# Row norms spread on chip by a 32x32 transpose instead of through DRAM, and sixteen empty matmuls ahead of the first values step

## The diff under test

The rows of x are now loaded one token of each block per partition, so that rstd comes out with one token per partition, and the store to DRAM and both loads from it are gone. VectorE transposes rstd, read with a stride of zero 32 times over, in 32x32 blocks into a part of `sum1`, so that each group of 32 partitions holds 128 of the tokens on all its partitions. Sixteen copies of 32 partitions x 128 elements, eight on VectorE and eight on ScalarE, bring these parts to all four groups of `rstd_rows`. ScalarE does its eight ahead of the high parts of steps 5 and 6 of x; VectorE transposes and copies ahead of their low parts. The tile of x and the weights of step 4 are loaded ahead of the last rows of x, and they are split ahead of the last square. Sixteen matmuls of 128x128 from two constant squares go to TensorE ahead of values step 0, into a bank that step 0 then starts anew.

```diff
--- before.py
+++ after.py
@@ -71,6 +71,9 @@
 OUT_HALVES = 2 * OUT_CHUNKS
 ROW_HALVES = 2 * TT
 OUT_SLOTS = 4
+QUADRANT = 32
+WARM_UP = 16
+QUADRANTS = P // QUADRANT
 
 
 def step_of(u, p):
@@ -111,8 +114,6 @@
         def sem(name):
             return ctx.enter_context(nc.semaphore(name))
 
-        rstd_dram = nc.dram_tensor("rstd_dram", (SEQ,), F32, kind="Internal").ap()
-
         with ExitStack() as early:
             fill = sb("fill", [P, P], scope=early)
         a_hi = sb("a_hi", [P, PRODUCTS * OPERAND], F32R)
@@ -133,7 +134,6 @@
         neg_tri = sb("neg_tri", [P, P], F32R)
         neg_ones = sb("neg_ones", [P, P], F32R)
         rstd_col = sb("rstd_col", [P, TT])
-        rstd_by_four = sb("rstd_by_four", [P, TT])
         ss_col = sb("ss_col", [P, TT])
         ms_col = sb("ms_col", [P, TT])
         neg_half = sb("neg_half", [P, 1])
@@ -232,9 +232,8 @@
         squared = sem("squared")
         ms_ready = sem("ms_ready")
         rstd_ready = sem("rstd_ready")
-        rstd_sent = sem("rstd_sent")
+        rstd_turned = sem("rstd_turned")
         rstd_spread = sem("rstd_spread")
-        rstd_col_loaded = sem("rstd_col_loaded")
         hn_done = sem("hn_done")
         a_summed = sem("a_summed")
         a_hi_done = sem("a_hi_done")
@@ -292,6 +291,16 @@
         final_done = sem("final_done")
 
         POOL_CONSTS = 4
+
+
+
+        def turned_part(q):
+            return sum1[q * QUADRANT:(q + 1) * QUADRANT, 0:P].rearrange("p (s t) -> p s t", s=TT)
+
+        def rstd_part(to, q):
+            return rstd_rows[to * QUADRANT:(to + 1) * QUADRANT, :].rearrange(
+                "p (s q t) -> p s q t", s=TT, q=QUADRANTS)[:, :, q, :]
+
         FINAL_PIECES = 2
 
         def final_pieces(s):
@@ -349,11 +358,8 @@
                 k = V_ORDER[i]
                 sp.dma_start(mix_tile(k), xT[:, k * SEQ:(k + 1) * SEQ]).then_inc(x_loaded[i], 16)
 
-
-            by_four = x.rearrange("t (q s) d -> (t q) s d", s=TT)
-
             def load_x_rows(s):
-                sp.dma_start(x_rows[:, s * D:(s + 1) * D], by_four[:, s, :]).then_inc(x_rows_loaded[s], 16)
+                sp.dma_start(x_rows[:, s * D:(s + 1) * D], x[s]).then_inc(x_rows_loaded[s], 16)
 
             def v_weights(i):
                 k = V_ORDER[i]
@@ -375,8 +381,10 @@
                 load_x(i)
                 load_v(i)
                 load_x_rows(i - 1)
+            load_x(4)
+            load_v(4)
             load_x_rows(3)
-            for i in (4, 5, 6):
+            for i in (5, 6):
                 load_x(i)
                 load_v(i)
             sp.dma_start(pool_scale_col[:, :], pool_scale).then_inc(scale_loaded, 16)
@@ -524,24 +532,19 @@
                 x_hi_of(i)
                 w_hi_of(i)
                 square_of(i - 1)
-            square_of(3)
             x_hi_of(4)
             w_hi_of(4)
+            square_of(3)
             for i in range(2, V_STEPS):
-                if i == 3:
-                    act.wait_ge(rstd_ready, 1)
-                    act.dma_start(rstd_dram.rearrange("(p s) -> p s", s=TT),
-                                  rstd_by_four[:, :]).then_inc(rstd_sent, 16)
+                if i == 2:
+                    act.wait_ge(rstd_turned, 1)
+                    for to in (2, 3):
+                        for q in range(QUADRANTS):
+                            act.activation(rstd_part(to, q), turned_part(q), ACT.Copy).then_inc(rstd_spread, 1)
                 if i + 3 < V_STEPS:
                     x_hi_of(i + 3)
                 if i > 2:
                     w_hi_of(i + 2)
-                if i == 3:
-                    act.wait_ge(rstd_sent, 16)
-                    act.dma_start(rstd_rows[:, :],
-                                  rstd_dram.partition_broadcast(P)).then_inc(rstd_spread, 16)
-                    act.dma_start(rstd_col[:, :], rstd_dram.rearrange("(s p) -> p s", p=P),
-                                  allow_slow_non_contiguous=True).then_inc(rstd_col_loaded, 16)
                 q, part = (i - 4) // 3, (i - 4) % 3
                 if i >= 4:
                     if part == 0:
@@ -551,7 +554,6 @@
                         a_hi_of(q, S2)
                     if part == 2:
                         if i == V_STEPS - 1:
-                            act.wait_ge(rstd_col_loaded, 16)
                             v_drain(0, 0)
                             v_drain(0, 1)
                         for op in (S4, S3, A12, A22):
@@ -843,7 +845,7 @@
             def hn_of(q):
 
                 if q == 0:
-                    dve.wait_ge(rstd_spread, 16)
+                    dve.wait_ge(rstd_spread, QUADRANTS * QUADRANTS)
                 for k in (2 * q, 2 * q + 1, KH + 2 * q, KH + 2 * q + 1):
                     dve.scalar_tensor_tensor(mix_tile(k), mix_tile(k), pre_gain_col[:, k:k + 1],
                                              rstd_rows[:, :], ALU.mult, ALU.mult).then_inc(hn_done, 1)
@@ -900,11 +902,18 @@
                         dve.tensor_scalar(count_fix[:, g * MAX_WINDOW:(g + 1) * MAX_WINDOW],
                                           positions[:, :], float(w), 1.0, ALU.mult,
                                           ALU.max).then_inc(vec_const, 1)
+            x_lo_of(4)
+            w_lo_of(4)
             dve.wait_ge(squared, TT)
             dve.tensor_scalar(ms_col[:, :], ss_col[:, :], 1.0 / D, EPS, ALU.mult,
                               ALU.add).then_inc(ms_ready, 1)
-            x_lo_of(4)
-            w_lo_of(4)
+            dve.wait_ge(rstd_ready, 1)
+            dve.transpose(sum1[:, 0:P].rearrange("p (s t) -> p s t", s=TT),
+                          rstd_col[:, :].unsqueeze(2).to_broadcast([P, TT, QUADRANT])).then_inc(rstd_turned, 1)
+            dve.wait_ge(rstd_turned, 1)
+            for to in (0, 1):
+                for q in range(QUADRANTS):
+                    dve.tensor_copy(rstd_part(to, q), turned_part(q)).then_inc(rstd_spread, 1)
             for i in range(2, V_STEPS):
                 if i + 3 < V_STEPS:
                     x_lo_of(i + 3)
@@ -1209,7 +1218,7 @@
                                pattern=[[-1, P]], channel_multiplier=1).then_inc(pool_const, 1)
             pool.wait_ge(ms_ready, 1)
             pool.wait_ge(vec_const, 1)
-            pool.tensor_tensor(rstd_by_four[:, :], ms_col[:, :], neg_half[:, 0:1].to_broadcast([P, TT]),
+            pool.tensor_tensor(rstd_col[:, :], ms_col[:, :], neg_half[:, 0:1].to_broadcast([P, TT]),
                                ALU.pow).then_inc(rstd_ready, 1)
 
             def mask(done):
@@ -1295,6 +1304,11 @@
                             mm.then_inc(v_rows_done, 1)
                 mm.then_inc(step_done, 1)
 
+
+            pe.wait_ge(pool_const, POOL_CONSTS)
+            for n in range(WARM_UP):
+                pe.matmul(bank(V_BANK[0][0])[:, 0:P], neg_ones[:, :], neg_tri[:, :], start=n == 0,
+                          stop=n == WARM_UP - 1, skip_group_check=True)
             for i in range(V_STEPS):
                 values_step(i)
 
```

## The computation

```python
def _rmsnorm(x, gain):
    x32 = x.astype(jnp.float32)
    y = x32 * lax.rsqrt(jnp.mean(x32 * x32, axis=-1, keepdims=True) + EPS)
    return (y * gain.astype(jnp.float32)).astype(x.dtype)

def reference(x, pre_norm_gain, w_in, w_pool, pool_scale, w_out, post_norm_gain):
    ...
    hn = _rmsnorm(h, pre_norm_gain[layer])
    proj = jnp.einsum('bsd,de->bse', hn, w_in[layer])         # 2048 x 6144
    q, k, v, g_a, u_b, g_b = jnp.split(proj, split_at, axis=-1)
    y_a = _stick_breaking(heads(q), heads(k), heads(v))       # 8 heads of 128
    y_a = y_a.transpose(0, 2, 1, 3).reshape(b, s, D_SB) * jax.nn.silu(g_a)
    y_b = _multiscale_pool(u_b, w_pool[layer], pool_scale[layer]) * jax.nn.silu(g_b)
    mix = jnp.concatenate([y_a, y_b], axis=-1)
    out = jnp.einsum('bse,ed->bsd', mix, w_out[layer])
    return h + _rmsnorm(out, post_norm_gain[layer])
```

## Where the time went without the edit

| | |
|---|---|
| time, median of 3 runs (lowest to highest) | 754.19 us (754.01 to 757.17) |
| time of the profiled execution, its span | 756.16 us, 754.4 us |
| TensorE (PE) busy | 736.1 us, 98% of the span |
| VectorE (DVE), ScalarE (ACT), GpSimd (POOL) busy | 481.5, 389.9, 62.4 us |
| first real matmul starts at | 5.26 us |
| DMA share, mean of the engines, 10 to 30 us | 1.01 to 1.06 |
| PE busy from 30 to 40, and from 40 to 60 us | 9.41, 18.16 us |
| PE busy from 60 to 100 us | 40.00 us |
| PE busy from 100 to 110, and from 110 to 120 us | 7.79, 8.67 us |

### Profiler output for the unedited kernel

One profiled execution on the slowest core, in us unless ns is written; L12 is line 12 of the kernel. 1 busy time (PEld: TensorE's weight loads), 2 busy tenths in 40 slices (PEclk: granted clock), 3 DMA queues, 4 the chain that ended last, 5 costly groups with the idle time before them and its releaser, 6 DMA issues.

```text
span 754.4 us, 11839 instructions
## 1 busy us (share of the span) xinstructions
PE 736.1 (98%) x4912; PEld 679.6 (90%) x4912; DVE 481.5 (64%) x572; ACT 389.9 (52%) x530; POOL 62.4 (8%) x85
## 2 busy tenths in 40 slices
PE   7999989999999999999999999999999999999996
PEld 5778879999999999999999999999998888888884
DVE  3379976767677767875786966776688532142333
ACT  4645466646656646665655566655569332132200
POOL 0000000110020110011100021020010000000000
PEclk9999999999999999999999999999999999999999
DMA  8944435666645756666555566556645613152242
GB/s 316 368 151 126 141 81 147 166 164 188 165 116 164 194 144 171 154 163 168 162 146 158 168 165 172 151 121 180 175 150 214 223 41 132 51 168 90 78 140 111
DMA packets 37060, 118.48 MB, mean 157 GB/s; under 512 B 4752, under 2 KB 5776, under 8 KB 36368
## 3 DMA queue, kind: packets, MB, share of 16 engines
q1 hardware_dynamic: 30288, 96.49, 37.1%
q0 software_dynamic: 5760, 20.97, 16.7%
q10 hardware_dynamic: 960, 0.27, 0.2%
HBM read 113.52 MB, written 4.20 MB: 156 GB/s over the span
## 4 chain that ended last, share of the span: by engine, by line
PE 83%; DVE 7%; DMA 4%; issue 3%; ACT 2%; SPq 1%; DVEq 0%; POOLq 0%; POOL 0%; ACTq 0%
PE ps L1257 27%; PE ps L1258 27%; PE ps L1259 27%; DMA mix<-xT 2%; PE ps L1348 1%; DVE mix L848 1%; DVE raw_lo L813 1%; PE ps L1346 1%; DMA rstd_rows<-rstd_dram 1%; DVE a_lo L881 1%; DVE a_lo L878 1%; DMA rstd_dram<-rstd_by_four 1%; ACT w_hi L470 1%; SPq L367 1%; DVE sum L853 0%
## 5 line engine op out<-in xcount | busy, mean ns | idle before, releaser
L1257 PE MATMUL ps<-a_hi,w_hi 128*128 128x256 f32 x1120 | 318.2, 284 | 3.5 <-ACT p_neg L571 1.3
L1258 PE MATMUL ps<-a_lo,w_hi 128*128 128x256 f32 x1120 | 316.9, 283 | 0.0
L1259 PE MATMUL ps<-a_hi,raw_lo 128*128 128x256 f32 x1120 | 316.8, 283 | 0.0
L813 DVE TENSOR_TENSOR raw_lo<-raw,w_hi 128x1024 fp32r<-128x1024 f32 x155 | 189.3, 1223 | 58.7 <-ACT w_hi L470 58.0
L1257 PEld LDWEIGHTS ps<-a_hi,w_hi 128*128 128x128 f32 x1120 | 214.8, 192 | 4.6 <-issue 3.0
L1258 PEld LDWEIGHTS ps<-a_lo,w_hi 128*128 128x128 f32 x1120 | 214.8, 192 | 0.4
L1259 PEld LDWEIGHTS ps<-a_hi,raw_lo 128*128 128x128 f32 x1120 | 214.8, 192 | 0.0
L470 ACT ACTIVATE w_hi<-raw 128x1024 fp32r<-128x1024 f32 x155 | 163.5, 1055 | 75.7 <-PE ps L1259 71.5
L1257 PE MATMUL ps<-a_hi 128*128 128x512 f32 x192 | 74.9, 390 | 0.0
L1258 PE MATMUL ps<-a_lo,a_hi 128*128 128x512 f32 x192 | 74.8, 390 | 0.0
L1259 PE MATMUL ps<-a_hi,a_lo 128*128 128x512 f32 x192 | 74.7, 389 | 0.0
(11 more groups left out here) (135 smaller groups left out, 869.1 us busy)
## 6 DMA issues: line engine op xcount, KB each, us to landing
raw<-w_heads SPq DMA_DIRECT2D x100, 512.0 KB, 4.2
raw<-w_heads POOLq DMA_DIRECT2D x40, 512.0 KB, 6.4
raw<-w_out SPq DMA_DIRECT2D x32, 512.0 KB, 4.9
raw<-w_v SPq DMA_DIRECT2D x15, 512.0 KB, 11.7
mix<-xT SPq DMA_DIRECT2D x16, 256.0 KB, 10.5
x_rows<-x SPq DMA_DIRECT2D x4, 1024.0 KB, 13.3
raw<-x SPq DMA_DIRECT2D x8, 512.0 KB, 4.4
out<-mix SPq DMA_DIRECT2D x6, 512.0 KB, 2.7
```

What stands on the lines that cost most here:

```text
L813: dve.tensor_tensor(raw_slot(raw_lo, slot), raw_slot(raw, slot), hi_slot(g).bitcast(F32), ALU.subtract).then_inc(w_split, 1)
L1257: pe.matmul(dst, sta[0], mov[0], start=first, stop=False, skip_group_check=True)
L1258: pe.matmul(dst, sta[0], mov[1], start=False, stop=False, skip_group_check=True)
L1259: return pe.matmul(dst, sta[1], mov[0], start=False, stop=last, skip_group_check=True)
```

## Expected

TensorE was taken to bound the kernel almost everywhere, with gains possible only where it waits in the first 113 us. The whole gain was the rstd chain's 3.3 us, giving 751.0 us, between 749.3 and 753.2.

## Measured

Change in run time: -0.2%.

| | before | after |
|---|---|---|
| median time | 754.02 us (753.08 to 757.17, 22 runs) | 752.54 us (751.48 to 753.92, 22 runs) |
| time of the traced execution | 756.16 us | 752.13 us |
| its span | 754.4 us | 750.4 us |

The change made the kernel 0.2% faster: the ratio is 0.998, with a 95% interval of 0.9974 to 0.9986. The medians differ by 1.5 us, but the two traced executions by 4.0 us.

A forecast was written before the change was run, and what follows sets the result against it.

The forecast's parts named there:

- The chain gains 3.3 us: 39.3 instead of 42.61: VectorE's first multiplication by rstd starts at about 39.3 instead of 42.61 us; this 3.3 us is the whole gain.
- The rows land 1.9 us later, and rstd, transpose and copies then lead to 39.3: Last rows of x land 1.9 us later; rstd at about 31.7 us, copies until about 34, multiplication at about 39.3.
- 0.2 us for the warm start: Empty matmuls speed values step 0, but step 1 waits for weights until 13.08 us and started at 13.25: 0.2 us left.
- TensorE idles a new 1.7 us before step 5, the old 2.4 us before steps 4 and 7 go: TensorE's waits in values steps: new 1.7 us before step 5, old 2.4 us gone; 0.9 us net with warm start.
- The waits in the units shrink by 2.4 us: At the first units, where TensorE idles 1.1, 1.1 and 1.3 us, the remaining idle time shrinks by some 2.4 us.
- Of the 14.7 us ahead of 42.61, most is two DMA trips, and ScalarE is held by the store: Mean squares (27.90) to multiplication (42.61 us): mostly two DMA trips; ScalarE held until 37.03, more by store than named matmul.

## Looking back

### Why the prediction was wrong on the size

The prediction was 751.0 us, a gain of 3.2 us; the gain is 1.5 us, with 752.54 us inside the range of 749.3 to 753.2. The mechanism held: a chain of work that starts with the first multiplication by rstd sets the time, and the spread on chip starts it earlier. The failed step is the size of that term, 3.3 us: it was counted from the start in one trace, and that trace stood 2.1 us above its kernel's median.

**Main cause of the outcome.** The kernel's time follows the moment at which VectorE first multiplies by rstd. From there a chain through VectorE and ScalarE runs to the first units: in seven traces of six different kernels TensorE's last wait there ends 70.33 to 70.37 us after that moment. With 2.1 us of useless work on VectorE put ahead of the multiplication the changed kernel took 754.74 us instead of 752.54, the same 2.1 us within 0.1. With the new spread alone, without the empty matmuls, it took 752.45 us, ratio 0.9979 to before; with the new spread and the empty matmuls, but the old order of loads and splits for step 4, it took 752.22 us. Either way the gain is there: the spread of rstd on chip is the whole of it.

**"The chain gains 3.3 us: 39.3 instead of 42.61" (the failed step).** The new start was right: 39.01 us. The old one was not the usual one. A second trace of the unchanged kernel began the multiplication at 40.07 us, in an execution of 753.32 us; the trace that the prediction read, at 42.61 us, took 756.16 us. Since time and start move together (2.84 and 2.54 us between these two), the median of before, 754.02 us, stands for a start near 40.7 us; this is an estimate from the second trace, 40.07 + 754.02 - 753.32 = 40.8, and from the first, 42.61 + 754.02 - 756.16 = 40.5. That of after, 752.54 us, stands for 39.01 + 752.54 - 752.13 = 39.4. The difference, 1.1 to 1.4 us, says how much earlier the chain starts at the medians; it is no check, since the medians went into it. The prediction subtracted a difference taken from an execution of 756.16 us from a median of 754.19 us. Both numbers stood in the table of the profile before: 756.16 - 3.3 is 752.9 us, 0.7 above the traced execution of after (752.13) and 0.3 above its median.

The traces by themselves give the same size. In three with the trips through DRAM (two of the kernel before, one with the empty matmuls alone) the multiplication came 14.7, 13.1 and 12.55 us behind the mean squares, 13.5 on average; in three with the new spread and the new order of step 4 VectorE was ready for it 9.56 to 9.57 us behind them. That saves 3.9 us, where the prediction had 5.2 (14.7 less 9.5). The mean squares themselves came 2.2 us later on average (29.45, 30.47 and 29.09 us against 27.90, 26.97 and 27.52), where it had 1.9. The rest is 1.7 us, against 1.5 between the medians. Three traces a side that move by 1 us or more are few; so this supports the size but does not fix it.

**Where the 2.5 us between the two traces of before lie.** The trips through DRAM took 5.97 and 6.75 us in one and 5.82 and 5.93 in the other, 1.0 us less. The mean squares came at 27.90 and 26.97 us, 0.9 us less, because the rows of x landed sooner. The store began 1.9 and 1.3 us behind them. In the first trace the store stood in ScalarE's queue beside a piece of work that waited for a tile of x from DRAM. All three hang on DMA traffic and on the queue, and none is a constant of the kernel.

**"The rows land 1.9 us later, and rstd, transpose and copies then lead to 39.3" (held).** From mean squares to multiplication the path is 9.6 us now (29.45 to 39.01), where it was 14.7 and 13.1 us in the two traces of before; but it begins 1.6 to 2.5 us later, which takes back 30 to 70% of what was won. ScalarE's eight copies took 0.33 us each, not 0.25; rstd was ready 1.3 us behind the mean squares, not 1.9; the two errors cancel. The 1.9 was a misreading: 29.84 us is when ScalarE's queue issued the store, not when rstd was ready. With the old order of step 4 put back, mean squares came at 27.70 us and yet the multiplication at 38.67, because VectorE first has to split step 4: the time was 752.22 us. So in the traces most of the later rows was paid for where VectorE was busy anyway; whether the new order costs up to 1 us in the time stays open, as the two kernels were not run side by side.

**"0.2 us for the warm start" (not seen).** With the empty matmuls alone the kernel took 754.08 us, ratio 0.9998 (0.9989 to 1.0007); this interval is too wide to tell 0.2 us from nothing, but the traces show no gain. TensorE finished step 0 sooner and waited 0.83 us for weights that depend on a transfer. In the changed kernel step 1 starts at 13.12 us with the empty matmuls and at 13.11 us without them; besides, this part does not lie on the chain through rstd. In the first trace of before the matmuls of 128x512 in step 0 stood 0.43 us apart from 8.9 to 10.1 us and 0.23 us from 10.45 us on, the same two distances as on either side of the fall of the granted clock to 0.50 told below; the clock's own column reads 1.00 in these first microseconds, so here only the distances show it. The Trainium skill says in "TensorE: Matmul & The Clock Gate", Part 1, section "What's actually happening", "the default state is throttled, and activity releases the throttle". These distances agree with that.

**"TensorE idles a new 1.7 us before step 5, the old 2.4 us before steps 4 and 7 go" (the first held, the second was read from one long execution, and neither mattered).** It waited 2.08 us before step 5 in the trace of after. The old waits before steps 4 and 7 were not in the second trace of before, which had 0.24 us in all ahead of the units. TensorE's waits before the units only move its slack: they came to 0.2, 0.8, 1.7, 2.1, 2.4, 2.6 and 3.1 us in the seven traces, and the last wait in the units ended at the same distance from the multiplication each time.

**"The waits in the units shrink by 2.4 us" (too much in this form).** They went from 3.5 to 2.4 us in the traces. TensorE also came to the units sooner by itself: its 384 matmuls of the values steps stood 0.229 us apart in after and 0.233 in before, which is 1.7 us by an estimate from these two distances. At the old distance the units' 2.4 us of waiting would have been about 0.7, so the chain would still have come last. The last wait ended when the chain did, 3.63 us earlier than in the first trace of before and 1.08 us earlier than in the second.

**"Of the 14.7 us ahead of 42.61, most is two DMA trips, and ScalarE is held by the store" (held).** The trips took 12.7 us. The second trace names the store itself for that hold, 3.4 us on ScalarE, where the first had named a matmul. The Trainium skill, "DMA: Bandwidth & Descriptors", section "Anatomy of one DMA — SWDGE (gpsimd) path", puts the fixed cost of one DMA at about 2.0 us. This store of 2 KB, issued from ScalarE's queue and not by the path of that section, took 5.8 to 6.0 us in three traces while the DMA engines were full (a share of 1.05 to 1.07 in the stretches around it). The figure is for another path, so the two do not contradict each other; for this store the measurement decides.

### What to carry to other kernels

Before a start time from one trace is used as the size of a gain, set that execution's own time beside the median: if it is off by more than the gain that is forecast, either subtract from the time of that execution or take a second trace. A step that hangs on DMA traffic (rows that land on a full queue, a round trip through DRAM) is the first suspect for such a spread. To learn whether a chain really sets the end, look for a distance that stays the same in several traces, and put a known delay ahead of it: here 2.1 us in gave 2.2 us out.

### What the runs showed of the hardware

- In the changed kernel without the empty matmuls a wait of TensorE of 3.1 us was followed by a granted clock of 0.50, which is 1.2 GHz: after the first matmuls of step 5 (0.23 us apart) those between 40.3 and 43.3 us stood 0.43 us apart, before the 0.23 us came back. A wait of 2.08 us, in after, was not followed by this. It did not cost time there, but only just: TensorE still had to wait for the chain at its last stop in the units, by about 0.09 us instead of 1.3. The gap and the fall had used up the rest of its slack. The gap before step 5 is one that the change itself opens; neither trace of before has it.
- Matmuls of 128x512 in the values steps started 0.2333 us apart in both traces of before and with the empty matmuls alone, and 0.2289 us apart in after and with the old order of step 4: 150 of them started between 60 and 95 us in each of the first three, 153 in each of the other two. In the changed kernel without the empty matmuls they were 0.229 us apart until the clock fell, and 0.233 after it came back. No run tells why; the chain through rstd set the time in all of them, so it did not show in the result.
- Copies of only 32 partitions x 128 elements took 0.33 us on ScalarE and 0.245 us on VectorE; a transpose of 128x128 in 32x32 blocks took 0.31 us.
